# A score stage with its scan chain first, an earlier last GLA head, three more piece areas, and inputs handed over as 128x1024 blocks

**Trace summary.** One profiled execution on the slowest core, in us unless ns is written; L12 is line 12 of the kernel. 1 busy time (PEld: TensorE's weight loads), 2 busy tenths in 40 slices (PEclk: granted clock), 3 DMA queues, 4 the chain that ended last, 5 costly groups with the idle time before them and its releaser, 6 DMA issues.

```text
span 435.3 us, 6346 instructions; the slowest of 8 cores (429.2 to 435.3 us)
## 1 busy us (share of the span) xinstructions
PE 391.8 (90%) x2146; PEld 336.4 (77%) x2146; DVE 255.5 (59%) x375; ACT 239.5 (55%) x358; POOL 23.6 (5%) x19
## 2 busy tenths in 40 slices
PE   2799999998999899964999999999999997976982
PEld 0567888897999688954979989899999985754771
DVE  3896588796245415555565545613324279777984
ACT  4898856984055324456565353512324498546674
POOL 3000300000000010000100120101110000000000
PEclk9999999999579999999799999999999999899998
DMA  7993081073339900010204863821448799999501
GB/s 203 320 291 108 2 234 56 19 224 126 101 116 282 285 10 2 0 50 0 96 2 127 308 216 125 294 92 62 145 117 313 225 304 328 307 283 284 159 1 49
DMA packets 35657, 68.19 MB, mean 157 GB/s; under 512 B 2137, under 2 KB 15065, under 8 KB 35626
## 3 DMA queue, kind: packets, MB, share of 16 engines
q1 hardware_dynamic: 35104, 67.30, 49.1%
q10 hardware_dynamic: 522, 0.50, 0.4%
HBM read 67.27 MB, written 0.52 MB: 156 GB/s over the span
## 4 chain that ended last, share of the span: by engine, by line
PE 68%; ACT 10%; DVE 9%; issue 8%; DMA 3%; ACTq 0%; DVEq 0%; SPq 0%
PE psT L946 12%; PE psC L668 7%; PE psT L957 7%; PE psB L747 6%; PE psA L747 5%; PE psB L691 5%; ACT HIGH L1064 5%; PE psA L916 3%; PE psB L967 3%; DVE LOW L597 3%; DMA RAW<-in_w_in 3%; PE psC L878 3%; PE psA L978 3%; PE psT L728 2%; DVE T L1688 2%
## 5 line engine op out<-in xcount | busy, mean ns | idle before, releaser
L597 DVE TENSOR_TENSOR LOW<-RAW,HIGH 128x1024 fp32r<-128x1024 f32 x74 | 89.3, 1241 | 33.2 <-ACT HIGH L1064 32.9
L1064 ACT ACTIVATE HIGH<-RAW 128x1024 fp32r<-128x1024 f32 x74 | 74.7, 1053 | 7.6 <-DMA RAW<-in_w_in 7.3
L946 PE MATMUL psT<-WT,hnh 128*128 128x512 f32 (+1 forms) x192 | 50.1, 347 | 0.0
L946 PEld LDWEIGHTS psT<-WT,hnh 128*128 128x128 f32 x192 | 34.0, 188 | 4.5
L946 PE MATMUL psT<-WT,hnl 128*128 128x512 f32 (+1 forms) x96 | 33.3, 347 | 0.0
L1457 DVE TENSOR_TENSOR ahl<-psT,ahh 128x512 fp32r<-128x512 f32 x8 | 5.5, 692 | 46.6 <-ACT ahh L1064 46.6
L916 PE MATMUL psA<-HT,QP 128*128 128x512 f32 (+1 forms) x144 | 30.2, 365 | 0.8 <-DVE QP L1457 0.8
L632 POOL TENSOR_TENSOR hnf<-hnf,small 128x1024 f32<-128x1024 f32 x8 | 16.2, 2025 | 260.3 <-DMA hnf<-in_x 260.3
L668 PE MATMUL psC<-HIGH,hTo 128*128 128x512 f32 x96 | 29.8, 409 | 0.5 <-DVE LOW L597 0.5
L916 PEld LDWEIGHTS psA<-HT,QP 128*128 128x128 f32 x144 | 24.8, 197 | 5.0 <-issue 1.2
L1308 ACT ACTIVATE T<-zn 128x1024 f32<-128x1024 f32 (+7 forms) x8 | 5.5, 685 | 41.4 <-DVE zn L1674 41.4
(11 more groups left out here) (228 smaller groups left out, 878.5 us busy)
## 6 DMA issues: line engine op xcount, KB each, us to landing
RAW<-in_w_in SPq DMA_DIRECT2D x64, 512.0 KB, 6.3
xt<-in_x_t SPq DMA_DIRECT2D x8, 512.0 KB, 11.4
RAW<-in_wk_t SPq DMA_DIRECT2D x8, 512.0 KB, 4.1
hnf<-in_x SPq DMA_DIRECT2D x8, 512.0 KB, 5.7
RAW<-in_w_out_sb SPq DMA_DIRECT2D x8, 512.0 KB, 8.7
RAW<-in_w_out_gla SPq DMA_DIRECT2D x8, 512.0 KB, 9.6
RAW<-in_w_out SPq DMA_DIRECT2D x8, 512.0 KB, 6.0
RAW<-in_w_ple_gate SPq DMA_DIRECT2D x8, 512.0 KB, 6.7
```

The costliest lines, as they stand in the source:

```text
L597: ins_of(LOW[raw_slot[n]][:, :], raw(n)[:, :], HIGH[high_slot[n]][:, :].bitcast(F32), ALU.subtract).then_inc(w_low, 1)
L946: mm = t.matmul(at((name, k))[:, (g - 4 * half) * P:BANK], h_, WT[:, g:4 * half + 4, j, b, :], start=j == 0 and (a, b) == PASSES[0], stop= ...
L1064: return s.activation(out_, in_, ACT.Copy, scale=scale)
```

**Timings so far.**

| | us |
|---|---|
| median of three timed runs (435.89, 436.1, 464.05) | 436.1 |
| the profiled execution, its own time | 436.9 |
| its slowest core's span (core 0) | 435.3 |
| spans of the other cores | 429.2 to 433.9 |

**Task.**

```python
h = rmsnorm(x, g_mix)
z = einsum('bsd,de->bse', h, w_in)
(q_a, k_a, v_a, lr_a, gate_a, q_b, k_b, v_b, gate_b, m_a, m_b) = split(z, points)
log_a = log_sigmoid(lr_a @ w_alpha + b_alpha) / 16
o_a = gla_mixer(q_a, k_a, v_a, log_a)        # 4 heads, chunks of 64
y_a = (rmsnorm(o_a, g_gla_out) * silu(gate_a)) @ w_out_gla
o_b = stick_breaking(q_b, k_b, v_b)          # 8 heads of 128, the scores below
y_b = (o_b * silu(gate_b)) @ w_out_sb
x = x + (sigmoid(m_a) * y_a + sigmoid(m_b) * y_b) @ w_out
x = x + sigmoid(rmsnorm(x, g_ple) @ w_ple_gate) * (p @ w_ple)
return rmsnorm(x, g_final)

# stick_breaking, for a block of queries
z = einsum('bhtd,bhsd->bhts', qblk, kt) * scale
log_1m = where(mask, log_sigmoid(-z), 0.0)
after = lax.cumsum(log_1m, axis=3, reverse=True) - log_1m
w = where(mask, exp(log_sigmoid(z) + after), 0.0)
o = einsum('bhts,bhsd->bhtd', w, vt)
```

**Change tried.**

**Score stage.** DVE's scan and subtract of group i stand right behind zn of group i, ACT's Exp and Ln right behind Abs and Relu. What stood between them (z_w, the turned weights' parts, the gb piece, the hnf slice) comes behind.

**Last heads.** The 15 score steps of head 2 stood between the qb pieces 2 to 7 as 2, 3, 2, 3, 2, 3; now 3 stand behind each of 2 to 6 and none behind 7. ACT takes head 2's `off` scores before the second half of the b queries.

**Areas.** ga1 and ga2 get areas of their own, used once (R1 + 56 and R1 + 60), and wait for the last tile that lay there; wkt0 keeps its area and waits for `diag` of head 2 where it waited for `off` of head 2. The pieces wkt1 and after take rotating areas that are free earlier. What the loads from wkt4 on wait for is as before; SP issues the same number of loads in the same order.

**Inputs.** The host lays the pieces out one after the other as `tiles`, each a contiguous 128 x 1024 block (4 KB a partition), and x as `x_slices` in the same form; SP's loads read those. The same 512 KB per load, the same number of loads.

```diff
             LATE_SCORES = {0: (GH - 3, range(HERE, HERE + 5)), 1: (GH - 3, range(HERE + 5, SCORE_STEPS))}
-            LATE_SCORES |= {i: (GH - 2, range(SCORE_STEPS * (i - 2) // 6, SCORE_STEPS * (i - 1) // 6))
-                            for i in range(2, KD)}
+            LATE_SCORES |= {i: (GH - 2, range(3 * (i - 2), 3 * (i - 1))) for i in range(2, KD)}
...
             high_parts("ga", 0)
+            take_off(GH - 2)
             take_queries(1)
-            take_off(GH - 2)
             take_turned(0)
...
-                 (piece_of["qb", 7], "cum"), (piece_of["wkt", 0], ("off", 2)), (piece_of["gb", 5], ("w", 6, 1)), (piece_of["gb", 6], ("w", 5, 1)),
+                 (piece_of["qb", 7], "cum"), (piece_of["ga", 1], ("y", GH - 1)),
+                 (piece_of["ga", 2], ("y", GH - 1)), (piece_of["wkt", 0], ("diag", 2)), (piece_of["gb", 5], ("w", 6, 1)), (piece_of["gb", 6], ("w", 5, 1)),
...
-                dst = raw(n)[:, :]
-                sy.dma_start(dst.rearrange("p (k n) -> p k n", k=k) if k else dst, src).then_inc(
-                    w_in_s[raw_slot[n]], 16)
+                sy.dma_start(raw(n)[:, :], tiles[n * P:(n + 1) * P, :]).then_inc(w_in_s[raw_slot[n]], 16)
...
-                sy.dma_start(hnf[k % 2][:, :, :], x.rearrange("(b p) d -> p b d", p=P)[:, :, k * P:(k + 1) * P]
+                sy.dma_start(hnf[k % 2][:, :, :].rearrange("p b d -> p (b d)"), x_slices[k * P:(k + 1) * P, :]
...
+def by_column_slice(x):
+
+    t, d = x.shape
+    return x.reshape(t // P, P, d // P, P).transpose(2, 1, 0, 3).reshape(d, t)
+
+
+def weight_tiles(pieces, w):
+
+    return np.concatenate([np.concatenate([w[m][k * P:(k + 1) * P, c0:c0 + width] for k in slices], 1)
+                           for m, slices, c0, width in pieces])
```

More of the change, by code:

```diff
@@ L143, in hybrid_block @@
             for n_, c_, i in gates_of(k, half):
-                stream_rows(n_, w_in, c_, [i])
+                stream_rows(n_, "w_in", c_, [i])
             if half == 0 and k:
[L146 to L151, removed]
-    stream_halves("ob", w_out_sb)
-    stream_halves("og", w_out_gla)
-    stream_halves("wo", w_out)
-    stream_rows("ple", w_ple, 0, range(PK))
-    stream_halves("pg", w_ple_gate)
+                stream_rows("wvb", "w_in", VB, [k - 1])
+                stream_rows("wva", "w_in", VA, [k - 1])
+    stream_rows("mb", "w_in", MB, range(LATE_1))
+    stream_rows("wvb", "w_in", VB, [KD - 1])
+    stream_rows("wva", "w_in", VA, [KD - 1])
+    stream_rows("mb", "w_in", MB, range(LATE_1, KD))
+    stream_halves("ob", "w_out_sb")
+    stream_halves("og", "w_out_gla")
+    stream_halves("wo", "w_out")
+    stream_rows("ple", "w_ple", 0, range(PK))
+    stream_halves("pg", "w_ple_gate")
+    return pieces, piece_of, HALF_ORDER, ends_of, GATES, gates_of, EARLY_GATE, GATE_AFTER, LATE_1, LATE_2
+def by_column_slice(x):
[4 more added lines that the diff above has]
+                           for m, slices, c0, width in pieces])
+def hybrid_block(nc, consts, x_slices, x_own, p_own, x_t, x_own_t, front_in, tiles, alpha, g_gla_out, g_final, out):
+    D, T = x_t.shape
+    NB, KD = T // P, D // P
+    QKW = alpha.shape[1]
+    RANK = (front_in.shape[1] - 2 * KD) // KD
+    GH, DV = g_gla_out.shape
+    SH = D // P
+    OWN = P // CORES
+    GW = GH * OWN
+    CPB = P // CHUNK
+    PK = p_own.shape[1] // P
+    assert QKW // GH == P and DV == 2 * P and NB == 8 and KD == 8 and SH == 8 and CPB == 2 and PK == 2
+    Q_SCALE = float(P) ** -0.5
+    pieces, piece_of, HALF_ORDER, ends_of, GATES, gates_of, EARLY_GATE, GATE_AFTER, LATE_1, \
+        LATE_2 = weight_plan(D, QKW, RANK, GH, DV, PK)
     name_of = {n_: k for k, n_ in piece_of.items()}
@@ L516, in load @@
             def load(n):
-                src, k = pieces[n]
                 if raw_before[n] is not None:
@@ L985, in late_gate @@
             def late_gate(i0, i1):
-                gate_pieces([("mb", MB, i) for i in range(i0, i1)])
+                gate_pieces([("mb", 0, i) for i in range(i0, i1)])
             pe.wait_ge(hn_low, 1)
@@ L1309, in _ @@
                     s.activation(T2[g][:, 0:(g + 1) * P], zn[g][:, :], ACT.Relu).then_inc(z_relu, 1)
+                    act.wait_ge(z_abs, i + 1)
+                    s.activation(a, a, ACT.Exp, scale=-1.0).then_inc(z_exp, 1)
+                    act.wait_ge(z_exp, i + 1)
+                    s.activation(a, a, ACT.Ln, bias=1.0).then_inc(z_ln, 1)
                 if 1 <= i <= NB:
@@ L1674, in _ @@
                     frees(v.tensor_tensor(zn[g][:, :], z, norm[:, 0:w], ALU.mult), ("z", g))
+                    dve.wait_ge(z_relu, i + 1)
+                    dve.wait_ge(z_ln, i + 1)
+                    v.tensor_tensor_scan(y[:, ::-1], a[:, ::-1], y[:, ::-1], 0.0, ALU.add, ALU.add).then_inc(cum, 1)
+                    dve.wait_ge(cum, i + 1)
+                    v.tensor_tensor(y, zn[g][:, :], y, ALU.subtract).then_inc(z_sum, 1)
                 if i >= 2:
@@ L1721, in _ @@
                     low_pieces(*POST[1 if k < KD - 1 else 4])
-                if ("gb", GB, KD - 1) in gates_of(k, 0) + gates_of(k, 1):
+                if ("gb", KD - 1) in [(n_, i) for n_, _, i in gates_of(k, 0) + gates_of(k, 1)]:
                     dve.wait_ge(gate_sig, 2)
```

77 lines of the change are left out of this document (26 added, 51 removed).

**Predicted.** The prediction took PE's work as the bound in long stretches, with PE idle time and low clock elsewhere. Gains of 1.1 + 1.1 + 5.8 = 8.0 us against the 436.1 us median gave 428.0 us, range 423 to 433.

**Effect.** New time over old: 0.9719, so faster.

| | before | changed |
|---|---|---|
| median | 435.99 us (8 runs) | 423.51 us (8 runs, 422.58 to 424.06) |
| the profiled execution | 436.9 us | 423.5 us |
| slowest core's span (core 0 both times) | 435.3 us | 421.9 us |

The ratio is 0.9719, 95% interval 0.9697 to 0.974: 12.5 us gained where 8.0 were forecast. The time lies inside the range of 423 to 433, at its edge, and it is faster by over 2%. Ratios compare fast runs alone: in some executions, whatever the kernel, the cores of one die show a lower granted clock and the time is some per cent longer (464.05 us before, the median counts it, the ratio does not).

What follows compares the result with a forecast made beforehand.

Steps and rivals of the forecast that it cites:

- the forecast A: Whole kernel: all three gains arrive, with the clock as it falls; 424.5 to 431 us, chance 0.55.
- rival C: Gate stage: the low clock behind the removed 1.08 us pause shortens too, 3.5 us less; 421 to 425, chance 0.17.
- The term for the end of the qb pieces: Behind the last qb piece: PE's 1.08 us wait for ACT's AT copies goes whole, 1.1 us gained, bounds 0.5 and 1.1.
- Front, 1.1 us: Kernel start: ka0 lands earlier as 4 KB runs, PE begins at about 13.1 us; 1.1 gained, bounds 0.4 and 1.28.
- Areas, 0: Loads ga1, ga2, wkt0, wkt1 land earlier where no PE wait names them; 0 us, bounds 0 and 1.3 gained.
- Score stage, 5.8 us: Score stage: shorter circle between ACT and DVE, last zn 6.7 us earlier; 5.8 us gained, bounds 3.1 and 6.7.
- Output stage, 0: Output stage: same instructions, ACT waits for PE's transposes, not loads; 0 us, at best 0.5 gained.
- rival B: Score or gate stage: low clock follows PE's remaining pauses and gives part of the gain back; 431 to 435, chance 0.18.
- D: Rival: ka0 lands no earlier, and PE's own scores hold the score stage's circle; 435 to 436 us, chance 0.06.
- E: Rival: contiguous blocks read by all eight cores land slower, costing time in the output stage; 437 to 444, chance 0.04.
- The signs named ahead: Profile features, from PE's first key product to the output stage's loads, that the prediction said would show it right.

Runs made afterwards that it cites:

- the reverse: The changed kernel without the contiguous blocks (weights and x slices read in place again), everything else of the change kept: ratio 0.9715.

**Why the prediction came out as it did.**

The range of 423 to 433 held by 0.5 us, and partly by luck. The time lies under the band of the forecast A (424.5 to 431) and in that of rival C (421 to 425), the likeliest time of 428.0 is 4.5 us off, and one miss took back a part of another.

**The term for the end of the qb pieces was mis-sized, and this is the step that failed.** It said that PE's wait of 1.08 us "goes whole: 1.1 us", and gave bounds of 0.5 and 1.1. The wait went whole. But what it costs was its own length plus the low stretch behind it: 6.8 us in the mean of the cores, 8.6 on core 0, 7.4 us of measured time with this edit alone. The prediction had the mechanism as rival C, with 3.5 us on top and a chance of 0.17, and sized it by a shorter stretch of 7 us less; the whole stretch of 10 to 17 us went, on every core. The rows held more than the prediction took from them: the earlier trace rows showed 0.59 right behind the pause of the earlier trace rows, and core 3, too, was at a mean clock of 0.975. C took that as a sign of a shorter stretch to be had; in the trace core 3 has a low stretch of 10.2 us there, core 0 17.1. Against C the prediction held that other pauses and PE's light work in this stretch stay. They stayed, and the clock was at 1.00 through the stage in all 40 core executions without this pause.

**Front, 1.1 us: wrong in size.** From the landing of the x_t slice ahead of it to that of ka0 it is 3.2 us before and 2.4 after in the mean of the cores (by the landings in the trace), so the loads do take less time. The queue's rate from 7 to 12 us was 286 GB/s (255 in the earlier trace rows), over the cores 286 to 304 (247 to 280 before). But the second x_t slice, ahead of ka0, lands anywhere from 7.8 to 10.1 us on the cores of these two executions, and this scatter is larger. Over the six kernels with blocks (48 core executions) the first key product starts at 14.29 us, over the eight without (64) at 14.66: 0.37 us, under the term's lower bound of 0.4. On core 0 of the profiled execution it went the other way by 1.99 us. The rule of the Trainium skill ("DMA: Bandwidth & Descriptors", section "Specifications"), line rate from 512 bytes on, would have given 0 for this term. In the gap between the landings (3.2 and 2.4 us) this case's trace does not agree with it; in the gain at the first key product, 0.37 us, 0 was nearer than 1.1. Between the runs with the blocks alone (1.7 us, interval 0.8 to 2.6) and the reverse (none) lies what the blocks are worth: nothing to 2.6 us, not settled further.

**Areas, 0: right.** The run with them alone has the ratio 0.9999 (0.9974 to 1.0023). PE's late waits (0.81 us here) scatter: over all cores and kernels the longest of a core is 0.4 to 2.4 us.

**Score stage, 5.8 us: right in the circle, somewhat off in PE's part.** The circle was to save 6.7 us up to the last zn; on core 0 it saved 6.83 (60.78 to 53.95), from zn to zn 0.9, 1.9, 1.6, 1.3 and then 1.2 together, where 1.0, 1.9, 1.55, 1.3 and 1.0 were forecast. PE's last wait was to end 3.8 us earlier; counted from the first scores it ended 3.6 earlier (59.81 to 56.20). A further wait of about 1.4 us behind it was to come, and did not come on any core. On core 0 the term, with the wait for `wh`, is 6.08 + 1.01 = 7.1 us, in the mean of the cores 5.3; the forecast lies between. The clock took its part: on the five cores where 3.4 us at the low level began at the end of PE's last wait or later the stage was 68.0 us long, on the three where they fell only ahead of it 66.6.

**Output stage, 0: nearly right.** ACT still waits 6.75 us for PE there, and for no load on any core. The 0.6 us more in the mean is the low clock of 3.4 us, which on six cores fell into this stage (85.5 us without it, 87.1 with it, to PE's last matmul); before, it did so on three.

**The sum.** For core 0: +2.0 (front), +0.8 (to the ga pieces), -8.6, -0.4, -6.1, -1.0, 0: -13.4, the difference of its spans. Forecast: -8.0. The clock step (7.5 us beyond the pause's own length) is more than the whole miss; the front took 3.1 of it back. The gain given back that rival B describes is small here (0.9 us of score stage and 0.6 of output stage in the mean); Of D one half was so on two cores, where ka0 landed no earlier (0 and 3); the other half, and E, did not happen.

**The signs named ahead.** No pause behind the transposes: so. The last zn 6 to 7 us earlier: 6.83 on core 0. The stage of turned weights 5 to 6 us earlier: 6.08 on core 0, 4.24 in the mean. The first key product near 13.1 us: 16.22 on core 0, 14.40 in the mean. The stages behind as long as before within 0.5 us: 1.05 shorter and 0.62 longer in the mean.

**What to carry to other kernels.**

Where a trace shows a low clock right behind a short pause of PE, price the pause at what the clock did there on every core, not at its own length: here 1.08 us of waiting were worth 7 us. A pause of the same length elsewhere in this kernel had no such price, so look at each place by itself. Where a dependent chain goes round two engines, move the independent work out of it on both in one step: each half alone gained nothing here (ratios 1.0025 and 1.0027); then look for the engine's idle time inside the circle and put that work there. A stage is done when PE is busy in all of it, which the window's busy time against its length tells at once.

**What was not expected of the hardware.**

- After a pause of PE of 1.08 us the granted clock went to 1.2 GHz 0.8 to 3.1 us later and stayed there for 10.2 to 17.1 us, while PE was busy; the same matmuls without the pause ran at 2.4 GHz throughout. One pause of 1.08 us, of 48, and two of 0.68, of 8, had no low stretch behind them. Of 66 pauses of 1.0 to 2.4 us in the stage after that, 65 had none.
- Low clock that fell on a part with waits cost nothing here: 3.4 us of it on five cores of the run with the score stage alone left the stage at 66.5 us, as on the three without.
- The landing of one and the same first load scatters by over 2 us between the cores of an execution (5.2 to 7.6 us in the changed kernel), more than the 0.37 us that the form of the loads is worth at the first key product.
